# Output projection in 512-column units with 2048-value weight loads by row half, and token rows for the expert gather rebuilt on TensorE

**Trace summary.** How to read it: one execution, slowest core, us unless ns; L and a number is a source line. 1 busy time by engine, 2 the same in 40 slices (tenths; PEclk the granted TensorE clock), 3 DMA queues, 4 the chain that set the end, 5 groups by cost and what they waited for, 6 DMA issues and landing times.

```text
span 1338.0 us, 20114 instructions
## 1 busy us (share of the span) xinstructions
PE 1088.2 (81%) x8612; PEld 649.9 (49%) x8612; DVE 480.2 (36%) x938; ACT 253.8 (19%) x365; POOL 260.4 (19%) x86
## 2 busy tenths in 40 slices
PE   7999988599679986999588966766689977897663
PEld 4999988599643433453242422322244433343222
DVE  6695797711662131203333211211212131121225
ACT  2434546623310100010010100000010100010002
POOL 5877755667520000000000000000000000000001
PEclk9999989899979988999899987878889998998888
DMA  7565533478629999999999999999999999999997
GB/s 220 189 186 178 163 109 122 132 288 310 278 104 405 411 420 420 421 421 420 420 421 422 421 420 421 421 421 420 422 421 420 400 421 419 422 421 421 420 420 275
DMA packets 109082, 463.80 MB, mean 347 GB/s; under 512 B 7002, under 2 KB 56570, under 8 KB 59578
## 3 DMA queue, kind: packets, MB, share of 16 engines
q1 hardware_dynamic: 107808, 459.30, 86.0%
q0 software_dynamic: 672, 2.94, 0.7%
q10 hardware_dynamic: 507, 0.21, 0.1%
HBM read 460.32 MB, written 2.10 MB: 346 GB/s over the span
## 4 chain that ended last, share of the span: by engine, by line
PE 39%; SPq 31%; DMA 13%; DVE 9%; ACT 4%; issue 3%; POOL 0%; DVEq 0%; ACTq 0%
PE psum L1406 39%; SPq L465 20%; SPq L470 10%; DMA ring<-in_exp_w_up 8%; DMA ring<-in_exp_w_down 4%; DVE psum L996 2%; DVE scratch L1039 1%; DMA rows<-in_x 1%; DVE region L1240 1%; ACT w_hi L665 1%; DVE scratch L1037 1%; DVE scaling L1167 1%; DVE scratch L1080 1%; ACT turned L823 1%; SPq L496 1%
## 5 line engine op out<-in xcount | busy, mean ns | idle before, releaser
L1406 PE MATMUL psum<-ring,turned 128*32 128x256 f32 (+2 forms) x3584 | 366.3, 459 | 105.3 <-DMA ring<-in_exp_w_up 98.3
L1240 DVE TENSOR_TENSOR region<-region,psum 128x512 f32<-128x512 f32 x248 | 154.9, 683 | 527.7 <-PE psum L1406 527.7
L1406 PEld LDWEIGHTS psum<-ring,turned 128*32 128x32 f32 (+2 forms) x3584 | 150.3, 125 | 320.7 <-DMA ring<-in_exp_w_up 152.1
L595 POOL TENSOR_TENSOR w_lo<-w_raw,w_hi 128x2048 fp32r<-128x2048 f32 x48 | 224.2, 4676 | 103.1 <-ACT w_hi L665 103.1
L1406 PE MATMUL psum<-ring,rows 128*32 128x512 f32 (+3 forms) x1120 | 186.3, 649 | 50.6 <-DMA ring<-in_exp_w_down 44.8
L625 POOL TENSOR_TENSOR region<-region,ring 128x512 f32<-128x512 f32 x2 | 2.5, 1271 | 939.1 <-ACT region L890 939.1
L1406 PEld LDWEIGHTS psum<-ring,rows 128*32 128x32 f32 (+2 forms) x1120 | 51.4, 127 | 151.6 <-issue 99.2
L665 ACT CAST w_hi<-w_raw 128x2048 fp32r<-128x2048 f32 x48 | 91.5, 1908 | 150.4 <-PE psum L1406 148.4
L1406 PE MATMUL psum<-rows,turned 32*128 32x512 f32 (+3 forms) x560 | 102.4, 620 | 1.5 <-ACT rows L854 1.5
L1406 PEld LDWEIGHTS psum<-turned,scaling 128*128 128x128 f32 x704 | 85.6, 198 | 32.2 <-issue 23.8
L996 DVE SCALAR_TENSOR_TENSOR psum<-scratch,psum 128x256 f32<-128x256 f32 x248 | 97.9, 485 | 0.0
(11 more groups left out here) (209 smaller groups left out, 717.9 us busy)
## 6 DMA issues: line engine op xcount, KB each, us to landing
ring<-in_exp_w_gate SPq DMA_DIRECT2D x128, 1024.0 KB, 25.1
ring<-in_exp_w_up SPq DMA_DIRECT2D x128, 1024.0 KB, 26.9
ring<-in_exp_w_down SPq DMA_DIRECT2D x128, 1024.0 KB, 26.0
w_raw<-in_w_in SPq DMA_DIRECT2D x16, 2048.0 KB, 8.9
w_raw<-in_w_out SPq DMA_DIRECT2D x8, 2048.0 KB, 8.1
rows<-in_x SPq DMA_DIRECT2D x2, 1024.0 KB, 6.9
region<-in_ln_g POOLq DMA_DIRECT2D x1, 1024.0 KB, 8.6
region<-in_ln_b POOLq DMA_DIRECT2D x1, 1024.0 KB, 11.0
```

Source lines behind the costliest of these rows:

```text
L595: nc.gpsimd.tensor_tensor(split_part(w_lo, j), raw_part(j), split_part(w_hi, j), ALU.subtract).then_inc(w_lo_ready, 1)
L1240: V.tensor_tensor(dst, dst, psum[:, 4 + i, :], ALU.add).then_inc(added, 1)
L1406: return nc.tensor.matmul(dst, lhs, rhs, start=first, stop=last)
```

**Timings so far.**

| | us |
|---|---|
| median of 3 runs | 1340.73 (1340.45 to 1346.93) |
| the profiled execution | 1339.78, its span 1338.0 |
| busy: TensorE / VectorE / ScalarE / GpSimd | 1088.2 / 480.2 / 253.8 / 260.4 |
| first to last matmul of the output projection | 241.3 to 349.5 |
| first gate-and-up matmul of the first expert | 383.6 |

**Reference program.**

```python
D_MODEL = 2048; SEQ = 256; N_GROUPS = 4; EXPERTS_PER_GROUP = 8; TOP_K = 2; D_EXPERT = 512
DN_ALPHA = 2 ** 0.25

def reference(...):
    h = layer_norm(x, ln_in_g, ln_in_b)
    z = jnp.einsum("btd,dc->btc", h, w_in[l])
    ...
    a_out = jax.nn.gelu(lru_g, approximate=True) * rg_lru(...)
    b_out = jax.nn.silu(layer_norm(b_c, conf_ln_g[l], conf_ln_b[l]))
    mix = jnp.einsum("btc,cd->btd", jnp.concatenate([a_out, b_out], axis=-1), w_out[l])
    h = layer_norm(DN_ALPHA * h + mix, ln1_g[l], ln1_b[l])
    ffn = hier_moe(h, ...)      # top-1 group of 4, then top-2 of its 8 experts, 12.6 MB of weights each
    return layer_norm(DN_ALPHA * h + ffn, ln2_g[l], ln2_b[l])
```

**Modification.** The output projection works on 512 columns at a time: a step is now 4 row tiles for 512 columns, with half as many matmuls of twice the width, and a 2 MB weight chunk holds one row half of 512 columns. So the first two chunks, four steps, are all of half 1. The order of the products and the amount of weights stay. VectorE evicts and takes statistics by 512 columns. The token rows for the gather are no longer made from the normed rows by GpSimd and VectorE with `ln1_g` and `ln1_b` spread over the partitions: TensorE transposes the scaled `h_t` back, and ScalarE copies it from PSUM to `tokens`. Besides, ScalarE takes a square root of a constant ahead of the norm, the matmuls for the ranks signal before those for the counts, and the gather of the first expert's second quarter moves ahead of its first gate-and-up piece.

```diff
--- before.py
+++ after.py
@@ -58,7 +58,9 @@
 PART = SLOT // 2
 CHUNK = SLOT // KD
 PAIRS = HALF // CHUNK
-OUT_CHUNKS = D // CHUNK
+WIDE = 2 * CHUNK
+OUT_COLS = D // WIDE
+OUT_CHUNKS = 2 * OUT_COLS
 GU_PIECES = 4
 DOWN_PIECES = 2
 KP = KD // GU_PIECES
@@ -113,8 +115,8 @@
 
 IN_ORDER = [("value", 0), ("gate", 0), ("value", 1), ("gate", 1), ("x", 0), ("g", 0), ("value", 2), ("gate", 2),
             ("value", 3), ("gate", 3), ("x", 1), ("g", 1), ("x", 2), ("x", 3), ("g", 2), ("g", 3)]
-OUT_ORDER = [(0, 1), (1, 1), (0, 0), (1, 0)] + [(n, half) for n in range(2, OUT_CHUNKS) for half in (1, 0)]
-OUT_LAST = [2 * len(IN_ORDER) + OUT_ORDER.index((n, 0)) + 1 for n in range(OUT_CHUNKS)]
+OUT_ORDER = [(0, 1), (1, 1), (0, 0), (1, 0), (2, 1), (2, 0), (3, 1), (3, 0)]
+OUT_LAST = [2 * (len(IN_ORDER) + OUT_ORDER.index((n, 0)) + 1) for n in range(OUT_COLS)]
 OUT_BANK = (0, 6, 4, 2)
 LRU_BANK = (6, 6, 7, 6)
 QUARTER_OF = {"x": 0, "g": 1, "value": 2, "gate": 3}
...
@@ -367,6 +368,7 @@
                      for i in range(END_BLOCKS)]
         down_slot = [ring[:, s, :].rearrange("p (c d) -> p c d", c=2) for s in range(RING)]
         raw_slot = [w_raw[:, s, :].rearrange("p (k c) -> p k c", k=KD) for s in range(RAW)]
+        raw_wide = [w_raw[:, s, :].rearrange("p (k c) -> p k c", k=CT) for s in range(RAW)]
 
         in_cols = [QUARTER_OF[q] * HALF + CHUNK * i for q, i in IN_ORDER]
 
@@ -381,13 +383,15 @@
 
             return psum[:, f, :].rearrange("p (k t) -> p k t", k=4)
 
-        def out_chunk(j):
-
-            return OUT_ORDER[j - 2 * len(IN_ORDER)]
+        def out_unit(j):
+
+            i = j - 2 * len(IN_ORDER)
+            n, half = OUT_ORDER[i // 2]
+            return n, half, i % 2
 
         def out_banks(n):
 
-            return slice(OUT_BANK[n % 4], OUT_BANK[n % 4] + 2)
+            return slice(OUT_BANK[n], OUT_BANK[n] + 2)
 
         def bank_part(f):
 
@@ -397,12 +401,12 @@
 
             if j < 2 * len(IN_ORDER):
                 return raw_slot[j // 2 % RAW][:, :, j % 2 * P:(j % 2 + 1) * P]
-            n, half = out_chunk(j)
-            return raw_slot[(len(IN_ORDER) + n) % RAW][:, half * CT:(half + 1) * CT, :]
+            quarter = j % 2 * CT // 2
+            return raw_wide[j // 2 % RAW][:, quarter:quarter + CT // 2, :]
 
         def split_part(w, j):
 
-            return w[:, j % 2, :].rearrange("p (k c) -> p k c", k=KD if j < 2 * len(IN_ORDER) else CT)
+            return w[:, j % 2, :].rearrange("p (k c) -> p k c", k=KD if j < 2 * len(IN_ORDER) else CT // 2)
 
         def by_piece_row(v):
 
@@ -442,21 +446,17 @@
         def _(sp):
             for t in range(TT):
                 sp.dma_start(rows[:, t, :], x_v[t]).then_inc(x_here[t], 16)
-            def load_chunk(i, src):
-                before_i = i - RAW
-                if before_i >= len(IN_ORDER):
-
-                    sp.wait_ge(w_lo_ready, OUT_LAST[before_i - len(IN_ORDER)])
-                elif before_i >= 0:
-
-                    sp.wait_ge(w_lo_ready, 2 * before_i + 2)
-                sp.dma_start(raw_slot[i % RAW], src).then_inc(chunk_here[i % RAW], 16)
+            def load_chunk(i, dst, src):
+                if i >= RAW:
+
+                    sp.wait_ge(w_lo_ready, 2 * (i - RAW) + 2)
+                sp.dma_start(dst[i % RAW], src).then_inc(chunk_here[i % RAW], 16)
 
             for i, c in enumerate(in_cols):
                 if i == 1:
 
                     sp.wait_ge(params_here, 16 * 10)
-                load_chunk(i, w_in_v[:, :, c:c + CHUNK])
+                load_chunk(i, raw_slot, w_in_v[:, :, c:c + CHUNK])
 
             def load_gu(s, q, expert, w):
 
@@ -478,15 +478,15 @@
                         load_down(s, j - GU_PIECES, expert, half)
 
             early_halves = 2 * (RING - MIX_SLOTS)
-            for n in range(OUT_CHUNKS):
-                load_chunk(len(in_cols) + n, w_out_v[:, :, n * CHUNK:(n + 1) * CHUNK])
-                if n == 2:
+            for i, (n, half) in enumerate(OUT_ORDER):
+                load_chunk(len(in_cols) + i, raw_wide, w_out_v[:, half * CT:(half + 1) * CT, n * WIDE:(n + 1) * WIDE])
+                if i == 3:
 
                     sp.wait_ge(lru_done, PAIRS)
                     sp.wait_ge(conf_done, 1)
-                if n >= 2:
-                    for half in range(n - 2, n - 1 if n < OUT_CHUNKS - 1 else early_halves):
-                        load_gu(FIRST_SLOT + half // 2, half // 2, 0, half % 2)
+                if i >= 3:
+                    for piece in range(i - 3, i - 2 if i < OUT_CHUNKS - 1 else early_halves):
+                        load_gu(FIRST_SLOT + piece // 2, piece // 2, 0, piece % 2)
 
             for x, (u, slots, lane, last, rank) in enumerate(SEATS):
                 expert = x
...
@@ -596,28 +596,16 @@
 
             for j in range(2 * (len(IN_ORDER) + OUT_CHUNKS)):
                 lower_w(j)
-                if j == 2 * len(IN_ORDER) + 3:
-
-                    pool.wait_ge(mix_lo, 2)
-                    pool.dma_start(gain1, io["ln1_g"][0].partition_broadcast(P)).then_inc(gain_here[1], 16)
-                    pool.dma_start(shift1, io["ln1_b"][0].partition_broadcast(P)).then_inc(gain_here[1], 16)
-
-
-            pool.wait_ge(gain_here[1], 32)
-            for t in range(TT):
-
-                pool.wait_ge(norm_ready, t + 1)
-                pool.wait_ge(h2_turned, 4 * (t + 1))
-                nc.gpsimd.tensor_tensor(rows[:, t, :], rows[:, t, :], gain1, ALU.mult).then_inc(h2_gained, 1)
-
-            pool.wait_ge(h2_ready, TT)
+
+
+            pool.wait_ge(h2_ready, 4 * TT)
             pool.wait_ge(pick_w_ready, 1)
             for t in range(TT):
                 ins = nc.gpsimd.tensor_scalar(out=by_piece_row(total[:, t]), in0=by_piece_step(tokens[:, t]), scalar1=ALPHA, scalar2=0.0,
                                               op0=ALU.mult, op1=ALU.add)
             ins.then_inc(total_ready, 1)
 
-            pool.wait_ge(gain_here[2], 32)
+            pool.wait_ge(gain_here, 32)
             for t in range(TT):
 
                 rest = total[:, t, 0:POOL_COLS]
...
@@ -800,6 +788,8 @@
 
 
             act.wait_ge(norm_p_ready, 1)
+
+            nc.scalar.activation(rt[:, 500:501], eps[:, :], ACT.Sqrt)
             for t in range(TT):
                 act.wait_ge(var_ready, TT + t + 1)
                 nc.scalar.activation(rstd[:, t:t + 1], moments[:, t, 1:2], ACT.Sqrt, bias=eps[:, 0:1]).then_inc(root_ready, 1)
@@ -810,8 +800,17 @@
                 ins = nc.scalar.copy(router_t[at, :], psum[at, t, 0:P])
             ins.then_inc(logits_copied, 1)
 
+            def take_tokens(t):
+
+                for q in range(QUARTERS):
+                    act.wait_ge(h2_back, t * QUARTERS + q + 1)
+                    nc.scalar.copy(tokens[:, t, q * 512:(q + 1) * 512].rearrange("p (k m) -> p k m", k=KP),
+                                   psum[:, 4 + q, :].rearrange("p (m k) -> p k m", k=KP)).then_inc(h2_ready, 1)
+
+            take_tokens(0)
             act.wait_ge(exps_in, 1)
             nc.scalar.activation(rt[:, 480:490], rt[:, 470:480], ACT.Exp).then_inc(exps_ready, 1)
+            take_tokens(1)
 
 
             nc.scalar.activation(sig[:, 0:1], eps[:, :], ACT.Silu)
@@ -1089,28 +1088,27 @@
             split_mix(0, CT)
 
 
-            for n in range(OUT_CHUNKS - 1):
-                cols = slice(n * CHUNK, (n + 1) * CHUNK)
+            for n in range(OUT_COLS - 1):
+                cols = slice(n * WIDE, (n + 1) * WIDE)
                 dve.wait_ge(w_used, OUT_LAST[n])
-                V.scalar_tensor_tensor(out=rows[:, :, cols], in0=rows[:, :, cols], scalar=ALPHA,
-                                       in1=psum[:, out_banks(n), 0:CHUNK],
+                V.scalar_tensor_tensor(out=rows[:, :, cols], in0=rows[:, :, cols], scalar=ALPHA, in1=psum[:, out_banks(n), :],
                                        op0=ALU.mult, op1=ALU.add).then_inc(out_taken, 1)
                 dve.wait_ge(out_taken, n + 1)
                 for t in range(TT):
                     m = step(V.bn_stats(out=stats[:, t, n, :], in_=rows[:, t, cols]))
 
-            n = OUT_CHUNKS - 1
-            cols = slice(n * CHUNK, (n + 1) * CHUNK)
+            n = OUT_COLS - 1
+            cols = slice(n * WIDE, (n + 1) * WIDE)
             for t in range(TT):
                 if t == 0:
                     dve.wait_ge(tile_done, 1)
                 else:
-                    dve.wait_ge(w_used, 2 * (len(IN_ORDER) + OUT_CHUNKS))
+                    dve.wait_ge(w_used, OUT_LAST[n])
                 V.scalar_tensor_tensor(out=rows[:, t, cols], in0=rows[:, t, cols], scalar=ALPHA,
-                                       in1=psum[:, OUT_BANK[n % 4] + t, 0:CHUNK], op0=ALU.mult, op1=ALU.add).then_inc(out_taken, 1)
+                                       in1=psum[:, OUT_BANK[n] + t, :], op0=ALU.mult, op1=ALU.add).then_inc(out_taken, 1)
                 dve.wait_ge(out_taken, n + t + 1)
                 link(V.bn_stats(out=stats[:, t, n, :], in_=rows[:, t, cols]))
-                aggregate(t, 8)
```

(79 more changed lines are left out.)

**Outcome.** The kernel now needs 1.5% less time.

| | before | after |
|---|---|---|
| median, us | 1343.49 (1340.45 to 1346.93, 4 runs) | 1323.1 (1321.71 to 1326.0, 4 runs) |
| ratio | | 0.985, 95% interval 0.9815 to 0.9886 |
| span of the profiled execution | 1338.0 | 1319.9 |
| first to last matmul of the output projection | 241.3 to 349.5 | 241.2 to 342.6 |
| first gate-and-up matmul of the first expert | 383.6 | 368.9 |

The kernel became 1.5% faster (20.4 us by the medians). The two profiled executions reach the projection at the same moment (241.3 and 241.2 us), so their 18.1 us of difference arise behind it. The forecast of 1318 us was 5 us too low, within its range.

What follows compares the result with a forecast made beforehand. From 435 us the DMA stream of expert weights was taken to bound the kernel until 1300 us. Gains of 13.5 (projection), 8.1 (logits) and 0.9 (ranks), about 22.5 us, gave 1318 us, range 1310 to 1327.

Steps and rivals of the forecast that it cites:

- an earlier first piece comes off the end one for one: Expert-weight stream: it restarts with the first gate-and-up piece (383.6 us); bringing that forward shortens the end nearly one for one.
- steps three and four of the convolution half fill TensorE's wait: Output projection, half 1: two more steps fill TensorE's 9.57 us idle time before the recurrence half, ending near 267 us.
- a step of 24 matmuls of 512 columns takes 5.4 us: Output projection, twelve remaining steps: each between 5.1 and 5.76 us, estimated 5.4, against 5.76 with 48 matmuls of 256 columns.
- GpSimd and VectorE collide at the start of half 0: Output projection: GpSimd's next w_lo operations will coincide with VectorE's split of half 0; 4 us charged.
- 13.5 us of forecast gain in the projection: Output projection's end: 267 + 4 + 12 x 5.4 = 336 us instead of 349.5.
- the router's logic starts 8.1 us sooner after the projection: After the projection: logits leave TensorE at 362.1 us, but token rows hold VectorE until 370.2; 8.1 us go.
- ScalarE's copies of the token rows: After the projection: the eight copies should just fit beside the router's logic.
- the earlier rank signal gives 0.9 us: Matmuls for the ranks signalled before those for the counts: gives about 0.9 us.
- the moved gather is neutral: Second gather ahead of the first gate-and-up piece: neutral, as it only changes places.
- The rival that each weight chunk would land too late: Output projection: chunks have about 9 us instead of 10.4, stalling it and pushing the gather back; 1348 us; slower given 0.02.

**Why the prediction was right, and where its terms were off.**

The main cause: the end of this kernel is set by a stream of expert weights that restarts when the first expert's first weights have been used, and the change brought that restart forward: the first load into a used ring slot from 389.2 to 372.6 us (16.6 us), the second from 396.6 to 378.2 (18.4 us). The profiled span fell by 18.1 us, the medians by 20.4, ratio 0.985. Of the 18.4 us, 6.8 come from a shorter output projection, 8.7 from VectorE no longer making token rows between the router's matmul and the router's logic and from the earlier rank signal, and about 1.0 from the gather moved forward. The remaining 1.9 us are that the first expert's first piece took 3.65 us instead of 5.54.

**That an earlier first piece comes off the end one for one: right.** In the kernels before and after and five variants of them the first gate-and-up matmul started between 364.3 and 387.3 us, and the time from there to the end was 950.6 to 954.8 us. Counted from the second load into a used slot it was 941.4 to 942.1 us in six of the seven, with no difference between before (941.4) and after (941.7). The stream ran at a DMA share of 1.01 and 420 GB/s before and after. Each part alone also moved the end: the new projection alone, with GpSimd's multiplication of the token rows held until VectorE had normed both tiles, gave a ratio of 0.9946, the new token rows alone 0.9908, and the product is the 0.985 of both.

**That steps three and four of the convolution half fill TensorE's wait: right.** The prediction had them end near 267 us; they ended at 267.4, while TensorE had idled 9.57 us before.

**That a step of 24 matmuls of 512 columns takes 5.4 us: right,** 5.44 measured. With the same chunks and order but matmuls of 256 columns a step took 5.76 us again and the eleven steps from the sixth on 63.4 us instead of 60.0. So of the 6.8 us the width carries 3.4 in those steps, and the earlier start of the sixth step the rest, most of it by the order.

**That GpSimd and VectorE collide at the start of half 0, the recurrence rows of the projection: right in kind, mis-sized.** The prediction charged 4 us; the fifth step ended at 282.6 us where it would have ended at 267.4 + 5.44 = 272.9, so the charge was 9.7. This is the step of the sum that failed: 5.7 us more than charged, and with 1.0 us of smaller differences it made 13.5 us of forecast gain in the projection into 6.8. VectorE's cast took 5.47 us and its subtraction 6.50 us, and with GpSimd held until both were done they took 1.23 and 2.29. Three things were left out of the 4 us. Both operations are caught in turn: the cast began at 265.17 while a GpSimd operation ran from 264.55 to about 269.5, and ended 1.1 us after that; the next GpSimd operation ended at 275.03, and the subtraction 2.2 us after that. Before the change GpSimd did not work at that moment: a wait behind its fourth operation held it until VectorE had split the half, and its next weights were rounded only at 274.7 us. Running two steps ahead handed it exactly the work that blocks VectorE, and the change also removed that wait, together with the loads that it guarded. With the wait put back alone, the fifth step took 8.6 us instead of 15.2. And TensorE, having waited twice, came back slower, with a granted clock of 0.78 over the fifth step: 3.27, 2.97 and 2.75 us for 8 matmuls each that take 1.98 at a granted clock of 1.00, 3 us more in that step.

The Trainium skill, "SBUF — State Buffer", section "Who interferes with whom", says that GpSimd and VectorE share a pair of SBUF ports as an exclusive lock, which whichever instruction issues first holds for its whole length; it names VectorE casts, which can take the pair, and VectorE operations with two SBUF inputs against a GpSimd instruction that reads SBUF. The traces agree: the cast and the subtraction ended 1.1 and 2.2 us after a GpSimd operation did, about their undisturbed durations (1.23 and 2.29 us). The same section says that a VectorE operation with at most one input in SBUF, outside the 2-port modes, does not contend; the traces agree there too, as the evictions that add PSUM to the rows took 0.69 us in the kernel before, beside a running GpSimd operation (280.44 us) as without one (274.68 us).

**That the router's logic starts 8.1 us sooner after the projection: right.** VectorE took the logits 20.5 us after the projection's last matmul before and takes them 12.4 us after it now, 8.2 less; 7.9 of them are the wait for the token rows. ScalarE's copies of the token rows ended at 361.2 us, ahead of the gather at 363.5, as forecast.

**That the earlier rank signal gives 0.9 us: 0.45 measured.** From the logits to the gather it was 8.99 us before and is 8.54 now. Before, VectorE had waited 0.49 us for the ranks; now they are there when it is done with the tokens' expert weights at 362.4 us, and no more than that wait could be gained.

**That the moved gather is neutral: off by about 1 us, in the kernel's favour.** It made the first gate-and-up matmul 0.8 us later, as 32 gather matmuls stood ahead of it instead of 16. But only one gather (2.05 us) instead of two (3.84 us) stands between the first two loads into used slots, and the second came 5.6 us behind the first instead of 7.4, in all four kernels with the new order against all three with the old one. The net is 1.0 us sooner. No run moved the gather alone, so this share is read from the traces.

**A shorter first piece, not in the prediction.** The first gate-and-up piece took 3.65 us instead of 5.54, another 1.9 us. In the kernel before, TensorE's granted clock was 0.50 in the 13 us ahead of it. The moved gather is not needed for this: with the new projection alone, in the old gather order, the piece took 3.65 us too. What raised the clock sooner there stays open.

**The rival that each weight chunk would land too late: not in this kernel,** where TensorE was busy in all of 282.6 to 342.6 us. It is near, though: with the new projection alone, and the loads of the layer norm's gain and shift moved into it, ScalarE once idled 7.07 us instead of 3.5 until a weight load landed, and two steps took 1.5 us longer.

Summed: 0.1 (start of the projection) + 6.8 (projection) + 8.2 (logits) + 0.45 (ranks) - 0.8 (gather ahead of the piece) + 1.9 (shorter first piece) + 1.8 (second load), about 18.4 us, and the profiled span fell by 18.1. The forecast had 22.5: the 5.7 us of the collision that were missing were partly covered by 2.9 us net that were not foreseen (1.9 + 1.8 - 0.8). That the total came so near is in part luck, two misses of opposite sign.

**What to carry to other kernels.**

Where a transfer stream bounds the rest, look for what restarts it, and cost a change by how much sooner that event comes. Work that is let run ahead brings its helpers' work with it: before moving steps forward, ask what GpSimd will then be doing while VectorE's operations on the critical path read SBUF, and hold GpSimd back by one wait if they meet; here such a wait took the projection from 101.5 to 95.8 us and the profiled span from 1319.9 to 1315.1. Look at what a removed wait had also kept apart: the kernel before had this one, for another purpose. A part tried alone can carry a conflict that the other part removes: the new projection alone had its way from the projection to the first piece at 37.4 us, and 34.0 with one changed wait. The end-to-end ratios, 0.9959 and 0.9946, have overlapping intervals and would not have shown it.

**What the runs showed of the hardware.**

A VectorE operation that takes 1.23 to 1.35 us undisturbed took 5.47 to 5.60 us when it met a GpSimd operation of about 4.6 us that reads SBUF, and the profile books the wait as busy time; so a duration far above that of the same operation elsewhere is a wait to be looked for. The order in which the two start decides, and it can be close: with the new projection alone VectorE's norm was recorded at 353.02 and GpSimd's multiplication at 353.04 us, and VectorE lost; in the kernel before, the same norm operation came 0.44 us ahead of GpSimd's and took its 1.35 us.

A matmul with 128 x 128 weights in fp32r costs 120 ns for 256 columns (5.76 us / 48) and 226.7 ns for 512 (5.44 us / 24), at a granted clock of 1.00. So 256 more columns cost 106.7 ns, 0.417 ns each, which is one cycle of 2.4 GHz. At that rate, as an estimate, 13.3 ns of each matmul do not depend on its width (120 - 106.7); doubling the width saves one of the two.

The Trainium skill, "TensorE: Matmul & The Clock Gate", section "Back-to-back issue gap", gives N / 2.4 + 2.5 ns for an isolated gap at full clock, 215.8 ns for 512 columns, and about 131 ns for 512 columns in a sustained stream of weight loads and matmuls. Here such a stream took 226.7 ns, so in this kernel the measurement decides against the 131 ns, and the figure for the isolated gap is 11 ns short.
